# Three groups' query projections ahead, the forgetting group's output projection apart, two squares by VectorE

### What is the reference?

```python
def reference(x, norm1_g, w_in, f_bias, sinks, mix_norm_g, w_out, norm2_g, w_gate, w_up, w_down, rel_bias, final_g):
    ...
    for l in range(DEPTH):
        h = rmsnorm(x, norm1_g[l])
        qa, ka, va, qb, kb, vb, qc, kc, vc, qd, kd, vd, fd = jnp.split(h @ w_in[l], offsets, axis=-1)
        o_a = dilated_mixture(to_heads(qa, H_A), to_heads(ka, H_A), to_heads(va, H_A), table_a)
        o_b = moba_attn(to_heads(qb, H_B), to_heads(kb, H_B), to_heads(vb, H_B), table_b)
        q_c = to_heads(qc, H_C).reshape(B, KV_C, rep_c, S, HEAD_DIM)
        o_c, _ = banded_attn(q_c, to_heads(kc, KV_C), to_heads(vc, KV_C), SWA_WINDOW - 1,
                             bias_c, sinks[l].reshape(KV_C, rep_c))
        ...
        log_f = jax.nn.log_sigmoid((fd + f_bias[l]).astype(jnp.float32)).transpose(0, 2, 1)
        o_d = forgetting_attn(to_heads(qd, H_D), to_heads(kd, H_D), to_heads(vd, H_D), log_f)
        mix = jnp.concatenate([from_heads(o_a), from_heads(o_b), from_heads(o_c), from_heads(o_d)], axis=-1)
        x = x + group_rmsnorm(mix, mix_norm_g[l]) @ w_out[l]
        h = rmsnorm(x, norm2_g[l])
        x = x + (jax.nn.silu(h @ w_gate[l]) * (h @ w_up[l])) @ w_down[l]
    return rmsnorm(x, final_g)
```

### What was edited?

The query projections of groups C, A and B, which stood among the steps of groups B's projections, C and A, move into the steps of group D's attention. The first two of eight output pieces, those of group D, are multiplied into a bank of their own between steps of group A (`out_first`); VectorE keeps the sum in a new tile and later adds it to the residual rows. The other output pieces start a sum of their own, and some move by one or two places, so that nothing but pieces 6 and 7 is left behind the last group's turn. VectorE squares the first two of the eight tiles of x. The turns of the residual and of the gate/up rows, and the fold of its squares, are written as pairs of 64-row matmuls. The turn of the last full chunk waits two pieces longer.

```diff
--- before.py
+++ after.py
@@ -78,6 +78,10 @@
 
 BAND = 32
 
+FIRST_OUT = 2
+
+VECTOR_SQUARES = 2
+
 
 def group_of(pair):
     return pair // 2
@@ -270,6 +274,19 @@
                 use("out", n, 0)
 
 
+    def out_first():
+
+        for half in range(2):
+            for n in range(FIRST_OUT):
+                if (half, n) == (0, 0):
+                    job("out_first", n, half)
+                else:
+                    step("out_first", n, half)
+                if half == 1:
+                    spend("out", n, 0)
+                    use("out", n, 0)
+        step("keep_first")
+
     for p, part, tiles in FIRST_LOADS:
         step("split_first", p, part)
         for k in tiles:
@@ -279,10 +296,14 @@
     for a in range(2):
         job("project_k", GROUP_D, a)
         spend("k", GROUP_D, a)
-    for half in range(2):
-        split(2 + half)
-        for k in range(half * NK // 2, (half + 1) * NK // 2):
-            step("square_x", k)
+    for k in range(VECTOR_SQUARES):
+        step("square_x", k)
+    split(2)
+    for k in range(VECTOR_SQUARES, NK // 2):
+        step("square_x", k)
+    split(3)
+    for k in range(NK // 2, NK):
+        step("square_x", k)
     step("table")
     project_tile(GROUP_D, 0)
     use("k", GROUP_D, 0)
@@ -320,38 +341,39 @@
     scores(GROUP_D)
     exp(0)
     exp(1)
+    project_q(GROUP_C)
     project_v(GROUP_A, (0,))
     turn(0)
     turn(1)
+    turn_q(GROUP_C)
+    project_q(GROUP_A)
     project_v(GROUP_A, (1,))
     values(0)
+    turn_q(GROUP_A)
+    project_q(GROUP_B)
     project_v(GROUP_A, (2,))
     values(1)
+    turn_q(GROUP_B)
     project_v(GROUP_A, (3,))
     norm_mix(GROUP_D)
     project_k(GROUP_B, 0)
     turn_mix(GROUP_D)
     project_k(GROUP_B, 1)
-    project_q(GROUP_C)
     project_v(GROUP_B, (0,))
-    turn_q(GROUP_C)
-    project_q(GROUP_A)
     scores(GROUP_C)
     exp(2)
     exp(3)
-    turn_q(GROUP_A)
     project_v(GROUP_B, (1,))
     turn(2)
     scores(GROUP_A)
     turn(3)
     values(2)
     exp(4)
-    project_q(GROUP_B)
+    out_first()
     values(3)
     exp(5)
     step("load_x_rows")
     turn(4)
-    turn_q(GROUP_B)
     project_v(GROUP_B, (2,))
     norm_mix(GROUP_C)
     turn(5)
@@ -366,22 +388,22 @@
     values(5)
     turn(6)
     turn(7)
-    out(0, 0)
+    out(2, 0)
     norm_mix(GROUP_A)
-    out(0, 1)
+    out(2, 1)
     values(6)
-    out(1, 0)
+    out(3, 0)
     values(7)
     for s in AFTER_VALUES:
         free(s, ("values",))
-    out(1, 1)
-    out(2, 0, 1)
+    step("add_first")
+    out(3, 1)
     turn_mix(GROUP_A)
+    out(4, 0)
     norm_mix(GROUP_B)
-    out(3, 0, 1)
+    out(4, 1)
+    out(5, 0, 1)
     turn_mix(GROUP_B)
-    out(4, 0, 1)
-    out(5, 0, 1)
     for n in (6, 7):
         out(n, 0)
     step("keep_y", 0)
@@ -403,7 +425,7 @@
                 step("square_y")
             elif (c, i) == (0, 4):
                 step("norm_y")
-            if c >= 1 and i == 1:
+            if c >= 1 and i == (1 if gu_width(c) == GU else 3):
                 step("turn_gu", c - 1)
                 step("gate", c - 1)
         step("drain_gu", c)
@@ -527,6 +549,7 @@
         total_c = sb("total_c", [P, PAIRS])
         inv = sb("inv", [P, PAIRS])
         h2 = sb("h2", [P, NK, OWN])
+        y_first = sb("y_first", [P, SEQ])
         rstd_row = sb("rstd_row", [P, SEQ])
         const = sb("const", [P, CONST_COLS])
         vec = sb("vec", [P, sum(VECTORS.values())])
@@ -643,6 +666,8 @@
         mix_gained = sem("mix_gained")
         out_done = sem("out_done")
         y_kept = sem("y_kept")
+        first_kept = sem("first_kept")
+        first_added = sem("first_added")
         y_turned = sem("y_turned")
         y_scaled_low = sem("y_scaled_low")
         y_scaled_high = sem("y_scaled_high")
@@ -700,6 +725,7 @@
                 "project_vc": lambda: (vc_ready, 1),
                 "project_q": lambda: (q_rows_ready, g + 1),
                 "turn_q": lambda: (queries_ready, g + 1),
+                "out_first": lambda: (first_kept, 1),
                 "turn_vc": lambda: (values_kept, values_count(GROUP_C, 0)),
                 "norm_mix": lambda: (g_mean_ready, g + 1),
                 "turn_mix": lambda: (mix_gained, 2 * (g + 1)),
@@ -711,6 +737,8 @@
             kind = what[0]
             if kind == "norm_mix":
                 return g_folded, what[1] + 1
+            if kind == "out_first":
+                return pieces_used, USED_AT[PIECE_AT["out", FIRST_OUT - 1, 0]]
             if kind.startswith("turn"):
                 return turns_done, TURN_JOBS.index(what) + 1
             if kind == "project_v" and what[2] < NT - 1:
@@ -951,7 +979,7 @@
                     act.wait_ge(x_landed[k], 16)
                     act.wait_ge(vec_landed, 16)
                     act.activation(h[:, :, k, 0, :], by_tiles(x_raw[k]), ACT.Copy, scale=vector("norm1", k)).then_inc(x_hi, 1)
-                elif e[0] == "square_x":
+                elif e[0] == "square_x" and e[1] >= VECTOR_SQUARES:
                     k = e[1]
                     act.activation(squares[k], x_raw[k], ACT.Square).then_inc(squared, 1)
                 elif e[0] == "sum_squares":
@@ -1086,6 +1114,9 @@
                     dve.wait_ge(x_hi, k + 1)
                     dve.scalar_tensor_tensor(h[:, :, k, 1, :], by_tiles(x_raw[k]), vector("norm1", k), as_f32(h[:, :, k, 0, :]), ALU.mult,
                                              ALU.subtract).then_inc(x_lo, 1)
+                elif e[0] == "square_x" and e[1] < VECTOR_SQUARES:
+                    k = e[1]
+                    dve.tensor_tensor(squares[k], x_raw[k], x_raw[k], ALU.mult).then_inc(squared, 1)
                 elif e[0] == "mean_squares":
                     dve.wait_ge(sums_turned, 1)
                     dve.tensor_scalar(mean[:], ps[:, VALUE, 0:NT], 1.0 / (SUM_COLS * D_MODEL), EPS, ALU.mult, ALU.add).then_inc(mean_ready, 1)
@@ -1169,10 +1200,17 @@
                     cols = slice(g * P, (g + 1) * P)
                     dve.wait_ge(g_rstd_ready, g + 1)
                     dve.tensor_scalar(mix[:, cols], mix[:, cols], g_rstd[:, g:g + 1], None, ALU.mult).then_inc(mix_scaled, 1)
+                elif e[0] == "keep_first":
+                    wait_job(dve, ("out_first", 0, 0))
+                    dve.tensor_copy(y_first[:], bank_of(("out_first", 0, 0))).then_inc(first_kept, 1)
+                elif e[0] == "add_first":
+                    dve.wait_ge(x_rows_landed, 32)
+                    dve.wait_ge(first_kept, 1)
+                    dve.tensor_tensor(x_rows, x_rows, y_first[:], ALU.add).then_inc(first_added, 1)
                 elif e[0] == "keep_y":
                     half = e[1]
                     cols = half_cols(half)
-                    dve.wait_ge(x_rows_landed, 32)
+                    dve.wait_ge(first_added, 1)
                     dve.wait_ge(*y_done(half))
                     dve.tensor_tensor(y[:, cols], y_bank(half), x_rows[:, cols], ALU.add).then_inc(y_kept, 1)
                 elif e == ("turn_y", 1):
@@ -1237,6 +1275,12 @@
 
                 pe.matmul(bank[side_rows(0)], rows, low, start=start, stop=stop)
                 return pe.matmul(bank[side_rows(1)], rows, high, start=start, stop=stop)
+
+            def turn_halves(bank, rows):
+
+                for side in range(2):
+                    mm = pe.matmul(bank[side_rows(side)], rows[:, side_rows(side)], ident, start=True, stop=True)
+                return mm
 
             def rows_of(k, t, end=None):
 
@@ -1403,15 +1447,27 @@
                             mm = pe.matmul(bank_of(e)[half, a * OWN:(a + 1) * OWN], mix[half, n * HEAD_DIM:(n + 1) * HEAD_DIM],
                                            flip[half, half], start=True, stop=True)
                     mm.then_inc(turns_done, 1)
+                elif e[0] == "out_first":
+                    _, n, half = e
+                    p, cols = PIECE_AT["out", n, 0], half_cols(half)
+                    if (n, half) == (0, 0):
+                        wait_bank(pe, e)
+                    wait_landed(pe, p)
+                    pe.wait_ge(mix_gained, n + 1)
+                    w = raw_piece(p)
+                    mm = own_rows(bank_of(("out_first", 0, 0))[:, cols], mix_turned[:, n, :], w[:, cols],
+                                  w[:, SEQ + cols.start:SEQ + cols.stop], n == 0, n == FIRST_OUT - 1)
+                    if half == 1:
+                        mm.then_inc(pieces_used, 1)
                 elif e[0] == "out":
                     _, n, half = e
                     p, cols = PIECE_AT["out", n, 0], half_cols(half)
                     wait_landed(pe, p)
                     pe.wait_ge(mix_gained, n + 1)
-                    if n == 0:
+                    if n == FIRST_OUT:
                         pe.wait_ge(top_ready, PAIRS - 1 + half)
                     w = raw_piece(p)
-                    mm = own_rows(y_bank(half), mix_turned[:, n, :], w[:, cols], w[:, SEQ + cols.start:SEQ + cols.stop], n == 0,
```

(9 more changed lines are left out.)

### Where does the old version spend its time?

One profiled execution on the slowest core, in us unless ns is written; L12 is line 12 of the kernel. 1 busy time (PEld: TensorE's weight loads), 2 busy tenths in 40 slices (PEclk: granted clock), 3 DMA queues, 4 the chain that ended last, 5 costly groups with the idle time before them and its releaser, 6 DMA issues.

```text
span 193.3 us, 3362 instructions; the slowest of 8 cores (189.5 to 193.3 us)
## 1 busy us (share of the span) xinstructions
PE 183.6 (95%) x1337; PEld 123.1 (64%) x1337; DVE 53.5 (28%) x111; ACT 62.1 (32%) x132; POOL 41.7 (22%) x62
## 2 busy tenths in 40 slices
PE   7999999999999999999999999999999999999960
PEld 3367659999886998779879875433333334666430
DVE  0276422266987003310341400111011011100021
ACT  2475950369026534101346663312000000000021
POOL 3000043999999820100001011010000000000001
PEclk9999999999999999999999999999999999999996
DMA  4999999999999991756999999999999999999802
GB/s 61 211 352 273 339 360 318 332 299 307 338 337 319 345 328 41 224 210 188 276 331 306 319 356 332 317 341 360 314 293 326 291 309 343 337 348 318 305 12 54
DMA packets 18232, 54.94 MB, mean 284 GB/s; under 512 B 2796, under 2 KB 3728, under 8 KB 18216
## 3 DMA queue, kind: packets, MB, share of 16 engines
q1 hardware_dynamic: 16744, 53.18, 85.4%
q0 software_dynamic: 848, 0.86, 1.7%
q10 hardware_dynamic: 624, 0.67, 1.3%
HBM read 54.42 MB, written 0.29 MB: 283 GB/s over the span
## 4 chain that ended last, share of the span: by engine, by line
PE 53%; issue 31%; DMA 5%; SPq 4%; ACT 2%; DVE 1%; POOL 1%; POOLq 0%; DVEq 0%; ACTq 0%
PE ps L1231 12%; PE ps L1233 10%; PE ps L1232 10%; PE ps L1238 9%; DMA raw<-in_weights 5%; SPq L841 2%; PE ps L1388 2%; PE ps L1360 2%; PE ps L1375 2%; SPq L838 2%; ACT w_hi L942 1%; ACT bias L956 1%; PE ps L1271 1%; PE ps L1403 1%; DVE w_lo L809 1%
## 5 line engine op out<-in xcount | busy, mean ns | idle before, releaser
L1239 PE MATMUL ps<-raw,h 128*64 128x128 f32 (+2 forms) x120 | 30.7, 400 | 0.0
L1238 PE MATMUL ps<-raw,h 128*64 128x128 f32 (+2 forms) x120 | 30.7, 400 | 0.0
L1231 PE MATMUL ps<-w_hi,h 128*128 128x256 f32 (+1 forms) x96 | 28.3, 295 | 0.6 <-DVE w_lo L809 0.6
L1232 PE MATMUL ps<-w_lo,h 128*128 128x256 f32 (+1 forms) x96 | 27.0, 282 | 0.0
L1233 PE MATMUL ps<-w_hi,h 128*128 128x256 f32 (+1 forms) x96 | 27.0, 281 | 0.0
L809 DVE TENSOR_TENSOR w_lo<-raw,w_hi 128x1024 fp32r<-128x1024 f32 (+1 forms) x12 | 15.8, 1332 | 24.2 <-ACT w_hi L942 24.2
L1238 PEld LDWEIGHTS ps<-raw,h 128*64 128x64 f32 x120 | 14.1, 137 | 12.4 <-issue 11.1
L1231 PEld LDWEIGHTS ps<-w_hi,h 128*128 128x128 f32 x96 | 18.1, 189 | 2.5 <-issue 1.4
L1232 PEld LDWEIGHTS ps<-w_lo,h 128*128 128x128 f32 x96 | 18.1, 189 | 0.0
L1233 PEld LDWEIGHTS ps<-w_hi,h 128*128 128x128 f32 x96 | 18.1, 189 | 0.0
L1231 PE MATMUL ps<-h,w_hi 128*128 128x512 f32 (+1 forms) x48 | 17.6, 366 | 0.0
(11 more groups left out here) (171 smaller groups left out, 348.8 us busy)
## 6 DMA issues: line engine op xcount, KB each, us to landing
raw<-in_weights SPq DMA_DIRECT2D x53, 512.0 KB, 18.4
tile_slots<-in_weights SPq DMA_DIRECT2D x16, 512.0 KB, 14.7
split_slots<-in_weights SPq DMA_DIRECT2D x15, 512.0 KB, 13.1
raw<-in_weights SPq DMA_DIRECT2D x9, 256.0 KB, 14.8
raw<-in_x_turned SPq DMA_DIRECT2D x8, 256.0 KB, 8.2
raw<-in_weights SPq DMA_DIRECT2D x2, 520.0 KB, 10.0
bias<-in_weights SPq DMA_DIRECT2D x2, 512.0 KB, 13.8
vals<-in_weights SPq DMA_DIRECT2D x2, 512.0 KB, 15.0
```

The lines of the kernel that those rows point to most:

```text
L1231: pe.matmul(bank, a[0], b[0], start=first, stop=False)
L1232: pe.matmul(bank, a[0], b[1], start=False, stop=False)
L1238: pe.matmul(bank[side_rows(0)], rows, low, start=start, stop=stop)
L1239: return pe.matmul(bank[side_rows(1)], rows, high, start=start, stop=stop)
```

### How long did it take before?

| | us |
|---|---|
| median of 3 runs | 194.89 (194.25 to 195.2) |
| profiled execution's own time | 195.05 |
| span of its slowest core, core 1 | 193.3 |
| spans of cores 0 to 7 | 189.5, 193.3, 192.0, 190.6, 190.7, 192.8, 191.8, 190.6 |
| granted TensorE clock of cores 0 and 1 (share of full) | 0.992, 0.990 |
| TensorE (PE) busy | 183.6 (95% of the span) |
| VectorE (DVE) / ScalarE (ACT) busy | 53.5 / 62.1 |
| weights and all else moved | 54.94 MB, 284 GB/s over the span |

### What was expected?

TensorE was taken to bound the kernel where the change acts, transfers second. Gains of 1.6 + 0.6 + 0.7 + 0.2 less 0.4 made 2.7 us off the slowest core: 192.1 us, range 190.0 to 194.2.

### Faster or slower?

The edit saved 0.63% of the run time.

| | before | after |
|---|---|---|
| median, us | 194.75 | 193.55 |
| ratio, with 95% interval | | 0.9937 (0.9918 to 0.9956) |
| profiled execution's own time | 195.05 | 192.88 |
| span of its slowest core | 193.3 (core 1) | 191.1 (core 0) |
| spans of its cores 0 to 7 | above | 191.1, 190.6, 190.3, 189.6, 190.4, 190.8, 189.3, 190.5 |

The kernel became faster by 0.63% or 1.2 us, where 2.7 us had been forecast; 193.55 lies inside the range, but the gain is less than half of the forecast one. Four of the 21 executions of after were slow ones of 213.5 to 220.9 us, with a granted clock of 0.82 to 0.85 on two or four cores; all ratios and all means over executions leave such executions out.

A forecast was written before the change was run, and what follows sets the result against it.

The forecast's parts named there:

- TensorE bounds, the transfers come second: Between 70 and 90 us TensorE is always busy, to 175 us it misses 0.75 of 85 us; transfers are the second limit.
- The early slots fill most of the 9.6 us hole: Between 70 and 90 us transfers run at 0.52; six query and two output slots freed earlier fill most of 9.6 us.
- Waits for the last pieces cost 1.6 us on the slowest core: At the very end, TensorE's waits for the last down pieces: 0.8 us shown, as much again estimated, about 1.6 us gained.
- Output pieces 6 and 7 behind the last group's turn wait 0.4 us: Right behind the last group's turn, these output pieces wait for its drain, a loss of 0.4 us by estimate.
- The way to the other side that had been named: Early query work delays softmax chain, new bank waited for, moved fillers uncover ScalarE waits, 0.5 us at five places: 195.9 us.
- The squares end a stall of 0.64 us: On TensorE's path, VectorE's squares free ScalarE for the next split, ending a 0.64 us stall; counted as 0.6 us.
- Turns and fold 0.7 us, the later turn 0.2 us: On TensorE's path, eight turns and the fold as pairs gain 0.7 us, the last full chunk's later turn 0.2 us.

### Why was the prediction too high?

**The main cause.** The change took 1.2 us off where 2.7 us were forecast, because two new waits on every core take 1.43 us where 0.4 us had been put down, and because ending the waits for the last weights is worth 0.8 us where 1.6 us had been put down. Group A's and group B's turned rows are now followed at once by output pieces that need them, and TensorE waits there for ScalarE's copy, 0.78 and 0.51 us; from the start of the turn to the next pass it takes 1.23 and 0.96 us, where it took 0.38 us in the kernel before, 1.43 us more together. With other pieces put in between, and nothing else changed, the stretch of TensorE from group D's scores to the fold of the residual's squares (the middle stretch) was 0.90 us shorter on all eight cores, 70.63 for 71.53 us, and the kernel took 192.81 us, 0.9902 of the kernel before, where the change takes 0.9937. The other 0.64 us that this stretch is longer than the 69.99 us of before stayed; a wait of 0.30 us at group B's norm, new in that order, is part of it, and the rest is open.

**TensorE bounds, the transfers come second: right for the changed kernel, less clear for the one before.** With the changed kernel's last six pieces cut to a quarter of their bytes no core waited for weights any more, and the time did not fall (ratio 0.9953, against 0.9937). In the kernel before the two lie closer together: given the squares, pairs and later turn alone, with the query and output pieces where they stood, TensorE's path (its time without the waits for weights) was 1.4 us shorter and the time the same (0.9998).

**"The early slots fill most of the 9.6 us hole": wrong.** On core 1 the transfers' share rose from 0.52 to 0.87 between 70 and 90 us and fell from full to 0.82 between 90 and 110: 3.4 of 9.6 us came back. It was enough all the same. Elsewhere the transfers move 290 to 360 GB/s in most of the 40 slices of the profile. The Trainium skill, "DMA: Bandwidth & Descriptors", section "Specifications", gives about 358 GB/s as the memory limit of one core; 39 of the 40 slices lie within it, and one early slice shows 379.

**"Waits for the last pieces cost 1.6 us on the slowest core": the size was off by a factor of two.** With the last six pieces light, the kernel before took 193.50 instead of 194.34 us, 0.8 us less. The 1.6 us were estimated from core 1 of one execution, which was its slowest because it waited most: from the residual's fold to the final norm it took 58.98 us, 2.14 more than the 56.84 us without such waits. The metric is the slowest of eight, and the opening loads spread the cores by themselves: over all profiled executions the first key matmul starts 7.6 to 10.0 us into the span and the first bias-table matmul 11.6 to 13.8 us after it, in whichever core it happens. Take one core's loss away, and another core, late from its start, is the slowest: with the light pieces it was one that had waited 1.5 us for x in the opening.

**"Output pieces 6 and 7 behind the last group's turn wait 0.4 us": this step failed most.** The new waits take 1.43 us. The one named was sized a little too small: the turn's 0.38 us is followed by a copy by ScalarE of 0.52 us for both pairs and the signals between, so that the next pass comes 0.58 us later than before, 0.51 us of it idle. The other, 0.85 us behind group A's turn, was put at nothing: piece 4 belongs to the group whose turn stands right ahead of it in the new order, as can be read from the plan, where before group B's fold and piece 3 stood there, of a group long done. The way to the other side that had been named, moved fillers that uncover waits on ScalarE of some 0.5 us at five places, so came true at two places.

**"The squares end a stall of 0.64 us": right for that core.** Over the eight cores the stretch from the first bias-table matmul to the sum of squares fell from a mean of 4.42 to 4.16 us, 0.26 us; on core 1 from 5.05 to 4.15. With all squares back on ScalarE it rose to a mean of 4.84. The stall is not gone everywhere: with two squares by VectorE, but without the moves, two of eight cores still took 4.46 and 4.74 us.

**"Turns and fold 0.7 us, the later turn 0.2 us": right in size, a little low, and partly by luck.** With turns and fold whole again the stretch from the fold to the final norm was 56.55 instead of 55.61 us on all cores, 0.94 us; what is left of the way down from 56.84, 0.3 us, is put down to the later turn, which no kernel had alone. But the working priced a whole turn at 0.37 us and a first pass longer by 0.05, and a paired one at 0.44 us, which leaves the turns no gain. It missed that the start of a whole turn also comes 0.10 us late (0.53 us after the pass before, where 0.43 is usual). Measured from the start of the last pass before it to the start of the second pass behind it, a turn of a full chunk costs 1.29 instead of 1.38 us and the fold 1.09 instead of 1.54, so half of the gain is the fold, which had no price of its own; the residual's two turns gained nothing (the middle stretch is 71.51 us with them whole, 71.53 with pairs). The rows of the fold, in core 1 of the kernel before and of the changed one:

```profile
128.41 0.61 PE L1432 MATMUL ps<-y_squares,const 128*128 128x1 f32 x4
128.95 0.64 PE L1238 MATMUL ps<-raw,h 128*64 128x512 f32 x1
```

This is before, whole, where the next pass starts 0.54 us later and lasts 0.64 instead of the usual 0.59 us. In pairs it is

```profile
129.13 0.38 PE L1489 MATMUL ps<-y_squares,const 128*64 128x1 f32 x8
129.33 0.62 PE L1276 MATMUL ps<-raw,h 128*64 128x512 f32 x1
```

and the next pass starts after 0.20 us, though the pairs have twice the records. The Trainium skill, "TensorEngine Tiling (Array Packing)", section "Key Properties", says that changing the tiling mode drains TensorE. These rows are in keeping with it: whole matmuls between passes of 64 columns of weights cost 0.1 us more at a turn and 0.45 us more at the fold than pairs. How much of that is a drain, and how much the whole matmuls themselves, no run here tells.

**The sum again, with what was measured.** A rough sum for the slowest core: waits for the last pieces -0.8, squares -0.3 to -0.9, pairs -0.9, later turn -0.3, middle stretch +1.5 (of it 1.43 the two waits): -0.8 to -1.4 us. Measured: -1.2 us. By means over the cores of the two profiled executions: -0.59, -0.26, -0.94, -0.30 and +1.38 make -0.7 us, and the mean span fell from 191.4 to 190.3; the other 0.4 us is the opening up to the first bias-table matmul, which the change does not touch.

**What the moves are for.** Without them, but with squares, pairs and the later turn, the kernel took as long as before (0.9998), though TensorE's path was 1.4 us shorter: its waits for the last pieces grew from 0.9 to 1.9 us in the mean and stood on every core. A shorter path asks for weights earlier; with the moves, which bring 3.4 us of transfers forward, only two cores waited, 0.3 us in the mean. So beside the other parts the moves are worth 1.2 us by the ratios (0.5 to 1.8 by their intervals), though the kernel before lost only 0.8 us to its transfers.

Open is how much of the change's time turns and squares each make: with the turns and the fold whole the ratio was 0.9935, with all squares by ScalarE 0.9936, neither to be told from 0.9937. The stretches say 0.94 and 0.7 us. These two kernels ran side by side, and their mean spans over all cores and executions, 191.26 and 190.96 us, lie 0.3 us apart, about as far as the stretches would have it; the changed kernel did not run beside them.

### What carries over to other kernels?

When work is taken from between two dependent steps to be done elsewhere, look at each place it leaves: ask of every piece that moves up whose result it reads, and how long that result takes from TensorE through ScalarE back to TensorE (here 0.85 us beyond the turn where it was behind group A's). Where the time is that of the slowest of several cores, size a wait by taking it away from all cores and timing that, not by reading it from the core that happened to suffer most. A part that shortens the path can be worth nothing until another frees the transfers: here squares, pairs and later turn gave no time without the moves. The moves without them were not run, so what they give by themselves is not shown.

### What did the runs show of the hardware?

Whole 128-column matmuls between passes of 64 columns of weights cost most, against pairs, where they are tiny: at the fold four records of one column held the stream 0.54 us, eight records in pairs 0.20 us, while at a turn the difference was 0.09 us. And the start of a core is uneven: in the eight profiled executions, all with the same work up to there, the first key matmul stood anywhere from 7.6 to 10.0 us into the span, by no rule that a core number shows; the slowest core's place changed from execution to execution.
